# Loads in the order of need, keys and values sent from ScalarE's queue, and w_o's second load behind the sample's values

### What is the reference?

```python
def layer(x, ...):
    u = rmsnorm(x, g_mix) @ w_in              # 1024 -> 512 pool + 512 value + 512 gate
    a, val, gate = split(u)
    ya = pool_mixer(concat(pool_hist, a))     # windows 2/4/8/16, then w_map
    yb = conv_mixer(concat(conv_hist, val * sigmoid(gate)))   # 31 taps, LayerNorm, swish
    x = x + concat(ya, yb) @ w_out
    x = x + cross_attn(rmsnorm(x, g_attn), mk, mv, w_q, w_o)  # 4 heads, 256 memory tokens
    h = rmsnorm(x, g_ffn)
    return x + (silu(h @ w_gate) * (h @ w_up)) @ w_down
# prompt:  mk, mv = rmsnorm(mem) @ w_k, rmsnorm(mem) @ w_v    (both are outputs too)
# samples: mk, mv come from cache_mem_k, cache_mem_v; pool_hist and conv_hist from the states
# outputs: y of both groups, new pool and conv states, mk and mv of the prompt
```

### What was edited?

GpSimd loads the second and third part of w_in each after the part before has landed, and w_k and w_v after the first matmul groups of tiles 1 and 2. The history tables and their selectors are loaded behind row block 11, under one semaphore. k_out and v_out are issued by ScalarE right behind the copy out of PSUM, from two buffers in place of one; the second one lies where the folded keys (`Mv`) come to lie, so that the fold's copies wait for v_out. The last four `cv` loads stand ahead of both loads of w_o for the samples, and the step that uses these is moved back by two to three gate groups.

```diff
@@ ffn_order
-                if bk == 0 and (t, j) == (3, 0):
+                if bk == 0 and (t, j) == (3, 2):
                     yield "turn_os", 0
-                if bk == 0 and (t, j) == (3, 1):
+                if bk == 0 and (t, j) == (4, 0):
                     yield "wo_s", 0
                     yield "add", "wo", US
                     yield "norm", ("n3", US)
-                if bk == 0 and (t, j) == (4, 1):
+                if bk == 0 and (t, j) == (4, 2):
                     yield "turn3", US
@@ buffers
-        kvov = at(Z + 16384, 8192, F32, "p (i n) -> p i n", i=4)
+        kvoL = [at(Z + 16384, 8192, F32, "p (i n) -> p i n", i=4), at(Z + 40960, 8192, F32, "p (i n) -> p i n", i=4)]
@@ scalar_program, "kv"
-                    if w:
-                        k.wait_ge("kv_out%d" % i, 0)
-                        k.wait_ge("kvb", (0, mc, half))
-                    e.activation(out=kvov[:, i, :], in_=bank(bank_of["kv", w, mc, half]), func=AF.Copy).then_inc(
+                    e.activation(out=kvoL[w][:, i, :], in_=bank(bank_of["kv", w, mc, half]), func=AF.Copy).then_inc(
                         *C.done("kvo", (w, mc, half)))
+                    k.wait_ge("kvo", (w, mc, half))
+                    e.dma_start(out=(ko_d, vo_d)[w][mc * 128:(mc + 1) * 128, half * 512:(half + 1) * 512],
+                                in_=kvoL[w][:, i, :]).then_inc(*C.loaded("kv_out%d" % i, w))
@@ scalar_program, "fold"
+                    for i in range(4):
+                        k.wait_ge("kv_out%d" % i, 1)
+                        k.wait_ge("kvb", (1, i // 2, i % 2))
                     k.wait_ge("fold_mm", (ic, hp))
@@ gpsimd_program
             for i in range(3):
+                if i:
+                    k.wait_ge("w_in%d" % (i - 1), 0)
                 load_w("w_in%d" % i, 0, w_in_v[:, :, i * 512:(i + 1) * 512], w_in_d[:, i * 512:(i + 1) * 512])
...
+            k.wait_ge("u_mm", ("a", 1, 0))
             load_w("w_k", 0, w_k_v, w_k_d)
+            k.wait_ge("u_mm", ("a", 2, 0))
             load_w("w_v", 0, w_v_v, w_v_d)
...
-            for b in range(12):
+            for b in range(NS):
                 load_sample("v", b)
 
             k.wait_ge("proj", ("sc", 15))
@@ 
             load_w("w_os1", 0, wosL[1], w_o_d[:, 512:1024])
-            for b in range(12, NS):
-                load_sample("v", b)
             load_wd(0)
@@ sync_program
             put("xs", US, XSv[0:NS, :], xs_d)
-            for r in range(2):
-                put("hst%d" % r, 0, ...)
-            for r in range(4):
-                put("hsc%d" % r, 0, ...)
             for u in range(4, 8):
                 rows_in(u)
-            put("wcs", 0, ...)
...
             for u in range(8, 12):
                 rows_in(u)
+            for r in range(2):
+                put("hist", ("p", r), ...)
+            for r in range(4):
+                put("hist", ("c", r), ...)
+            put("hist", "wcs", ...)
...
+            put("hist", "all", ...)
             conv_in(0)
...
-            for w, od in enumerate((ko_d, vo_d)):
-                for mc in range(2):
-                    for half in range(2):
-                        k.wait_ge("kvo", (w, mc, half))
-                        put("kv_out%d" % (2 * mc + half), w, ...)
```

More of the change, by code:

```diff
@@ L674, in tensor_program @@
                     i = take("mm", "hist_p", "ds", 3)
-                    k.wait_ge("selp", 0)
-                    for r in range(2):
-                        k.wait_ge("hst%d" % r, 0)
+                    k.wait_ge("hist", "all")
                     for g in range(4):
@@ L696, in tensor_program @@
                 elif what == "hist_c":
-                    k.wait_ge("selc", 0)
+                    k.wait_ge("hist", "all")
                     k.wait_ge("prod_s", 3)
@@ L1259, in vector_program @@
                 elif what == "prod_s":
-                    k.wait_ge("wcs", 0)
+                    k.wait_ge("hist", "all")
                     for r in range(4):
-                        k.wait_ge("hsc%d" % r, 0)
+                        k.wait_ge("hist", "all")
                         e.tensor_tensor(out=hscv[0:120, r, :], in0=hscv[0:120, r, :], in1=wcsv[0:120, :], op=ALU.mult).then_inc(
@@ L1265, in vector_program @@
                 elif what == "hist_c":
-                    k.wait_ge("w30", 0)
-                    k.wait_ge("bdw", 0)
+                    k.wait_ge("hist", "all")
                     k.wait_ge("gls", 0)
@@ L1290, in vector_program @@
                     k.wait_ge("hs", ("mem", 1))
-                    e.tensor_copy(out=kvn[w][:, mc, half * 512:(half + 1) * 512], in_=kvov[:, 2 * mc + half, :]).then_inc(
+                    e.tensor_copy(out=kvn[w][:, mc, half * 512:(half + 1) * 512], in_=kvoL[w][:, 2 * mc + half, :]).then_inc(
                         *C.done("kvb", (w, mc, half)))
@@ L1469, in load_sample, with clear @@
                 load_w("kvr%d" % i, (kind, b), kvrv[:, i, :, :], (ck_d if kind == "k" else cv_d)[b])
+            def clear():
+                e.memset(tmpv, 0.0).then_inc(*C.done("zero_tmp", 0))
+                e.memset(atv[:, :, :, 0:2], 0.0).then_inc(*C.done("zero_at", 0))
+                e.memset(Xcv[:, :, 0:SHIFTS - 1], 0.0).then_inc(*C.done("zero_xc", 0))
             for i in range(3):
+                if i:
+                    k.wait_ge("w_in%d" % (i - 1), 0)
                 load_w("w_in%d" % i, 0, w_in_v[:, :, i * 512:(i + 1) * 512], w_in_d[:, i * 512:(i + 1) * 512])
-            e.memset(tmpv, 0.0).then_inc(*C.done("zero_tmp", 0))
-            e.memset(atv[:, :, :, 0:2], 0.0).then_inc(*C.done("zero_at", 0))
-            e.memset(Xcv[:, :, 0:SHIFTS - 1], 0.0).then_inc(*C.done("zero_xc", 0))
+                if i == 0:
+                    clear()
             e.dma_start(out=wmapv, in_=wmap_d.rearrange("g c d -> c g d")).then_inc(*C.loaded("wmap", 0))
+            k.wait_ge("u_mm", ("a", 1, 0))
             load_w("w_k", 0, w_k_v, w_k_d)
+            k.wait_ge("u_mm", ("a", 2, 0))
             load_w("w_v", 0, w_v_v, w_v_d)
@@ L1561, in sync_program @@
             put("xs", US, XSv[0:NS, :], xs_d)
-            for r in range(2):
-                put("hst%d" % r, 0, hstv[0:120, r, :], sp_d.rearrange("b t c -> (b t) c")[120 * r:120 * r + 120, :])
-            for r in range(4):
-                put("hsc%d" % r, 0, hscv[0:120, r, :], sc_d.rearrange("b t c -> (b t) c")[120 * r:120 * r + 120, :])
             for u in range(4, 8):
                 rows_in(u)
[L1568 to L1572, removed]
             for u in range(8, 12):
                 rows_in(u)
+            for r in range(2):
+                put("hist", ("p", r), hstv[0:120, r, :], sp_d.rearrange("b t c -> (b t) c")[120 * r:120 * r + 120, :])
+            for r in range(4):
+                put("hist", ("c", r), hscv[0:120, r, :], sc_d.rearrange("b t c -> (b t) c")[120 * r:120 * r + 120, :])
+            put("hist", "wcs", wcsv[0:120, :], wcs_d)
+            put("hist", "w30", w30v[0:NS, :], w30_d)
+            put("hist", "bdw", bdwv, bdw_d)
+            put("hist", "selp", selpv[0:120], selp_d.rearrange("p (r g b) -> p r g b", r=2, g=4))
+            put("hist", "all", selcv[0:120], selc_d.rearrange("p (r b) -> p r b", r=4))
             conv_in(0)
@@ L1588, in sync_program @@
             conv_in(3)
-            for w, od in enumerate((ko_d, vo_d)):
-                for mc in range(2):
-                    for half in range(2):
-                        k.wait_ge("kvo", (w, mc, half))
[L1593 to L1599, removed]
+            k.wait_ge("io_full", "pool_p")
+            put("io2", "pool_p", pp_d, iov[1:16, 0, :])
+            k.wait_ge("io_full", "conv_p")
+            put("io", "conv_p", cp_d, iov[2:32, 1, :])
             k.wait_ge("turn_s", "z")
```

### Where does the old version spend its time?

One profiled execution on the slowest core, in us unless ns is written; L12 is line 12 of the kernel. 1 busy time (PEld: TensorE's weight loads), 2 busy tenths in 40 slices (PEclk: granted clock), 3 DMA queues, 4 the chain that ended last, 5 costly groups with the idle time before them and its releaser, 6 DMA issues.

```text
span 1051.3 us, 15380 instructions; the slowest of 8 cores (1035.0 to 1051.3 us)
## 1 busy us (share of the span) xinstructions
PE 903.6 (86%) x5384; PEld 495.5 (47%) x5444; DVE 502.7 (48%) x840; ACT 390.6 (37%) x756; POOL 52.7 (5%) x71
## 2 busy tenths in 40 slices
PE   2688788876789999978759999999999999999775
PEld 1234333573344444545435546646655655645441
DVE  2038565385568778633211262263254235264456
ACT  5435532715486766754323101101101110102455
POOL 3000000002000000001020000000000000000000
PEclk9889898898999999989879999999999999999897
DMA  9994465808993233224699152052041032000123
GB/s 206 241 172 125 103 98 86 179 1 172 222 224 61 50 56 61 41 35 66 101 133 150 24 75 41 1 80 41 1 60 31 2 47 44 1 1 1 80 101 142
DMA packets 55796, 88.24 MB, mean 84 GB/s; under 512 B 12109, under 2 KB 29765, under 8 KB 55690
## 3 DMA queue, kind: packets, MB, share of 16 engines
q0 software_dynamic: 36208, 52.37, 32.7%
q1 hardware_dynamic: 19514, 34.89, 11.1%
HBM read 126.81 MB, written 12.12 MB: 132 GB/s over the span
## 4 chain that ended last, share of the span: by engine, by line
PE 65%; DVE 12%; ACT 8%; issue 6%; DMA 6%; SPq 1%; another core or an unknown queue 0%; DVEq 0%; ACTq 0%; POOL 0%; POOLq 0%
PE ps L619 61%; DMA arena<-w_in 4%; DVE arena L1157 3%; ACT arena L943 2%; DVE arena L1395 2%; DMA arena<-cv 2%; PE ps L630 2%; PE ps L808 1%; SPq L1536 1%; ACT ps L1097 1%; DVE arena L1312 1%; DVE arena L1322 1%; DMA k_out<-arena 1%; DVE arena L1176 1%; DVE arena L1334 1%
## 5 line engine op out<-in xcount | busy, mean ns | idle before, releaser
L619 PE MATMUL ps<-arena 128*128 128x344 bf16 (+5 forms) x4530 | 830.3, 343 | 74.3 <-ACT arena L1070 25.4
L619 PEld LDWEIGHTS ps<-arena 128*128 128x128 bf16 (+2 forms) x4588 | 436.8, 100 | 440.2 <-issue 135.4
L1070 ACT ACTIVATE arena<-ps 128x344 f32<-128x344 f32 x132 | 59.8, 457 | 390.8 <-PE ps L619 390.6
L1354 DVE TENSOR_TENSOR arena<-ps,arena 128x344 bf16<-128x344 f32 x132 | 67.7, 516 | 277.5 <-PE ps L619 241.0
L1157 DVE TENSOR_TENSOR arena<-arena,ps 128x1024 f32<-128x1024 f32 (+1 forms) x136 | 165.8, 1219 | 70.6 <-PE ps L619 61.6
L943 ACT ACTIVATE arena<-arena 128x1024 bf16<-128x1024 f32 (+1 forms) x70 | 73.7, 1053 | 74.1 <-DVE arena L1157 73.1
L1148 DVE TENSOR_TENSOR arena<-ps,arena 128x1024 bf16<-128x1024 bf16 (+1 forms) x37 | 42.3, 1144 | 61.6 <-PE ps L630 61.6
L1395 DVE SCALAR_TENSOR_TENSOR arena<-arena,ps 128x256 f32<-128x256 bf16 x128 | 53.8, 420 | 21.2 <-PE ps L860 9.9
L953 ACT ACTIVATE arena<-arena 128x1024 bf16<-128x1024 f32 (+1 forms) x53 | 60.2, 1143 | 3.2
L630 PE MATMUL ps<-arena 128*128 128x128 bf16 (+1 forms) x432 | 34.9, 227 | 30.4 <-ACT arena L953 22.2
L630 PEld LDWEIGHTS ps<-arena 128*128 128x128 bf16 (+1 forms) x432 | 28.4, 103 | 45.3 <-issue 39.5
(11 more groups left out here) (111 smaller groups left out, 353.3 us busy)
## 6 DMA issues: line engine op xcount, KB each, us to landing
arena<-x SPq DMA_DIRECT2D x32, 512.0 KB, 12.9
arena<-ck POOLq DMA_DIRECT2D x16, 512.0 KB, 7.0
arena<-cv POOLq DMA_DIRECT2D x16, 512.0 KB, 9.0
y<-arena SPq DMA_DIRECT2D x16, 512.0 KB, 2.6
arena<-w_gate POOLq DMA_DIRECT2D x4, 1024.0 KB, 20.4
arena<-w_up POOLq DMA_DIRECT2D x4, 1024.0 KB, 26.0
arena<-w_down POOLq DMA_DIRECT2D x4, 1024.0 KB, 10.1
arena<-w_in POOLq DMA_DIRECT2D x3, 1024.0 KB, 37.7
```

The lines of the kernel that those rows point to most:

```text
L619: ins = e.matmul(out=out, lhsT=l, rhs=r, start=(i == 0), stop=(i == n - 1))
L1070: e.activation(out=fsgv[:, s, :], in_=bank(bank_of["gate", bk, t, j])[:, 0:FT], func=AF.Silu).then_inc(*C.done("gated", (bk, t, j)))
L1354: e.tensor_tensor(out=intv[:, j, FT * t:FT * (t + 1)], in0=bank(bank_of["up", bk, t, j])[:, 0:FT], in1=fsgv[:, fs_at[bk, t, j] % 2, :], op ...
```

### What were the times without the change?

| | before |
|---|---|
| time, median of 3 | 1053.72 us (1051.65 to 1053.74) |
| profiled execution, its own time | 1053.3 us |
| its span, slowest core | 1051.3 us (cores: 1035.0 to 1051.3) |
| PE busy | 903.6 us, 86% of the span |
| DVE, ACT busy | 502.7 and 390.6 us |
| chain that ended last, by engine | PE 65%, DVE 12%, ACT 8%, issue 6%, DMA 6%, SPq 1% |

### What was predicted before the run?

One chain, nearly everywhere TensorE's matmuls, sets the end and waits for transfers in three places where the change acts. Terms 12 + 5 + 17 = 34 us, 1053.7 - 34 = 1020 us; range 1008 to 1034 in 8 of 10 cases.

### What happened to the run time?

Run time went down by 1.5%.

The changed kernel takes 1037.59 us (median of 4 runs, 1035.84 to 1039.97) against 1053.63 us in the same job. The ratio is 0.985, 95% interval 0.983 to 0.988, so 16 us are won where 34 were forecast; the time lies above the stated range of 1008 to 1034. On the chip of the experiments some neighbouring cores ran at a lower granted clock in most executions (the kernel before took 1068 us there), so a run is given there by the mean span of its cores with a clock above 0.94, called the mean core span (1042.7 us for the kernel before), and a whole time only where all eight cores kept that clock.

The account below looks back on a forecast made before the run.

Parts of the forecast that it names:

- The start: TensorE's wait for w_in's last third: with 2.7 MB held back it lands at about 43 us, winning 12 us.
- w_k and w_v took bandwidth from w_in: At the start, w_k, w_v and the history tables are the moved bytes beyond the 9 MB needed; 2.7 MB are 12 us.
- Keys and values: k_out's 8.91 us landing falls away, v_out's landing partly replaces it and ScalarE pays eight issues; 5 us won.
- the wait for k_out falls away: In keys and values, the 8.91 us for k_out to land before ScalarE may reuse the buffer disappear.
- the landing of v_out, counted against it: In keys and values, a landing about as long as k_out's precedes the fold's evacuation, partly under remaining matmuls.
- The sample's values: TensorE's 17.21 us wait for cv's block 12 goes once cv loads precede w_o's; 17 us won.
- blocks 12 to 14 could go near 500 us: Sample's values: these cv loads issue near 500 us and land in time; block 12 was issued at 526.84 before.
- w_o's second load would land before it is wanted: Sample's values: w_os1 lands around 545 us, ahead of its user, which has moved back.
- the feed-forward part would move as a block: The feed-forward part behind the sample's values is matmuls end to end and simply moves forward.
- The strongest way to the other side: Held-back loads return the 12 us, v_out costs 10, the 17 return as w_os1 and w_down waits: about 1058 us.

### Why was the prediction right in its direction and wrong in its size?

Main cause of the measured gain: TensorE no longer stands still before the sample's last value blocks; that stage is 11.5 us shorter, of 17.2 us on the mean of the cores. With the cv loads moved ahead of the w_o loads, alone, the mean core span (cores of lower clock left out) fell by 14.2 us, and one execution took 1038.35 us. Main cause of the shortfall: the change loads the three thirds of w_in one after the other, each only once the one before has landed. With that waiting taken out of the changed kernel, and nothing else, the mean core span is 1017.9 us, 24.8 less than the kernel before on the same chip; with it 1030.1 us, in another job, where the kernel before has 1045.4. To the end of the mixer the waiting costs 11.5 us between two runs of one chip (162.8 and 151.3 us).

- The start, where the last third of w_in was to land earlier, forecast at 12 us, measured 4.0 us at the end of the mixer on the mean of the cores. This is the step that failed. The prediction took 2.7 MB that were held back, divided them by the 223 GB/s seen before, and so had the last third of w_in land at 43 us. Counting bytes takes for granted that the transfer engines are kept busy. The diff makes GpSimd wait between the thirds, the prediction gave that no price, and the engines ran part empty: 1.7 MB from 25 to 40 us, against 3.1 MB with the thirds issued back to back. The last third landed between 45.2 and 55.3 us, mean 50.7, against 54.7 before. Without the waiting it landed at 43.4 us on the one core where TensorE still had to wait for it, and the mixer's stage was 15.2 us shorter than before (14.2 against two runs of its own chip with the old start). So without the waiting the forecast landing would have been about met, in part by luck, as one of its reasons was false.
- That reason is that w_k and w_v took bandwidth from w_in. They stand behind w_in in the same queue; holding them back alone moved the landing by 0.7 us. Putting the history tables later still, on top of the change, moved the mean landing by 1.0 us. How much the tables took in their old place, ahead of the row blocks, was not tried alone; with w_k and w_v excluded they are what is left of the held-back bytes, and that is argued, not shown.
- Keys and values, forecast at 5 us, measured 2.3 us (1.1 to 2.2 with that part alone, by what it is set against). That the wait for k_out falls away was right. The size was taken from the chain's 8.91 us piece, whereas TensorE's stop behind it was 3.38 us on that core and 2.8 on the mean; and the landing of v_out, counted against it, cost TensorE at most 0.27 us in the changed kernel.
- The sample's values, forecast at 17 us, measured 11.5 us in the trunk's stage (12.5 with that part alone). The mechanism was right; the term was mis-sized by taking the chain's whole piece from issue to landing, 17.21 us. TensorE was busy for the first 3.4 us of it and then did 1.9 us of value steps between its two stops; it stood still for 12.1 us on that core and 9.8 us on the mean, and the slower clock behind the stop added some 3 us. The claim that blocks 12 to 14 could go near 500 us was wrong too, they went at 520 us, but that cost nothing on seven cores and 0.3 us on the eighth.
- That w_o's second load would land before it is wanted, and that the feed-forward part would move as a block, held: no wait for w_o appears, and the last stage takes 449.1 us against 448.6.
- The strongest way to the other side named a start that gives its gain back because the held-back loads run into the later row blocks. Most of the gain was lost, but through the waiting between the thirds; putting the held-back tables still later gave back only 1.0 us of the mean landing.

Sum as measured on the mean of the cores: 4.0 + 2.3 + 11.5 - 0.6 = 17.2 us, where 12 + 5 + 17 = 34 was forecast. Correcting the sizes of the last two terms alone would have given 12 + 2.3 + 11.5 = 26 us; without the waiting 24.8 us were measured.

### What carries over to other kernels?

A piece that the chain gives to a transfer runs from issue to landing; what removing it is worth is the time in which the engine of the path stood still, to be read from that engine's own timeline on every core. Before holding a load back to free bandwidth, see from the landings whether it was in flight beside the urgent one or already queued behind it: behind it in the same queue it cost next to nothing here, and a wait on the landing of one piece before the next is issued only empties the engines. A count of bytes gives a landing time only if nothing in the program leaves the engines without work on the way.

### What did the runs show of the hardware?

With w_in loaded third by third, neighbouring cores landed apart. In the kernel before the last third landed on all eight cores between 53.6 and 55.3 us; in the changed kernel it landed at 54.3 and 48.0 us on cores 0 and 1, 45.2 and 54.9 on 2 and 3, 51.6 and 49.9 on 4 and 5, 55.3 and 46.7 on 6 and 7: in every pair one early and one late, with sums of 100.2 to 102.2. With the tables issued still later, the two landings of a pair lay 1.2 to 4.2 us apart in place of 1.8 to 9.7. The time is that of the slowest core, so the early ones did not count. The Trainium skill, HBM Reference, section "Specifications (TRN2)", states that two cores share one memory's bandwidth; the pairs of landings fit that, but no run here shows which cores share.

A stored byte of w_in costs more than one of a row block: from 30 to 35 us on the changed kernel's core 0, with a third of w_in nearly alone in flight, 129 GB/s moved at a DMA share of 0.90, and from 20 to 25 us, with row blocks beside it, 298 GB/s at 0.82. The page's totals fit a load that reads float32 and stores bfloat16 being counted by what it stores: 126.81 MB read from memory for 88.25 MB moved.

After a stop of 11.4 us for w_in the next eight matmuls took 3.57 us, and 1.89 us where TensorE had not stopped: the granted clock of the changed kernel's core 0 from 50 to 55 us is 0.50, which is the 1.2 GHz level. So a removed wait gives back this time too.
